# Column statistics of an attention softmax through VectorE's 32x32 transposes, with other banks and queues

### Which function is being tuned?

```python
def attend(q_blk):                       # 8 heads, 2 components c, 128 queries, 1024 keys
    s = jnp.einsum('bqhcd,bkhcd->bhcqk', q_blk, k, preferred_element_type=jnp.float32)
    p = jax.nn.softmax(s, axis=-1)       # over the keys
    a = p[:, :, 0] - lam * p[:, :, 1]
    return jnp.einsum('bhqk,bkhe->bqhe', a.astype(v.dtype), v)

def conv_ffn(h, w_up, conv_w, conv_b, w_down):
    u = dwconv3(h @ w_up, conv_w) + conv_b
    gate, val = jnp.split(u, 2, axis=-1)
    return (jax.nn.silu(gate) * val) @ w_down
```

### Which lines change?

The folded column maxima and sums (now padded to 288 columns, 9 blocks of 32) are transposed in 32 x 32 blocks by VectorE, so that lane i of each quadrant of 32 partitions holds the statistics of column 32j+i, and reduced to 9 numbers for each lane. For the sums, a product with a 0/1 matrix that is 1 where two lanes have the same place in their quadrants adds the four quadrants. For the maxima, the 9 numbers are first placed in four column groups, one for each quadrant (36 columns), so that the product only gathers them, and VectorE takes their maximum. A second 32 x 32 transpose of the 9 numbers, repeated 32 times, gives the row for all partitions in SBUF. The reciprocal is taken of 9 columns instead of 268. T falls away; M comes one part later than T came and D one part later than before. Up projections take three bank pairs, the residuals of the later stages four banks instead of two, x's first three tiles are issued from ScalarE's queue, and in the final norm the sum of the two halves is folded into the bias of the logarithm and the first half is stored from ScalarE's queue.

```diff
-        def k_step(h, before, turned, spread, after):
-            return (before + ["T"] + turned + ["M"] + spread
-                    + [("k", h, range(0, 6)), "D", ("k", h, range(6, KT))] + after)
+        def k_step(h, before, spread, after):
+            return before + ["M"] + spread + [("k", h, range(0, 7)), "D", ("k", h, range(7, KT))] + after
...
-            k_step(2, [("v", 0, 4, range(0, 6))], [("v", 0, 4, range(6, 7))], [("v", 0, 4, range(7, KT))], []),
+            k_step(2, [("v", 0, 4, range(0, 7))], [("v", 0, 4, range(7, KT))], []),
...
-            return bank(O_BANK[m] if s == 0 else m % 2)[:, 0:W - 2 * s]
+            return bank(O_BANK[m] if s == 0 else (0, 1, 6, 7)[m % 4])[:, 0:W - 2 * s]
...
-            load_x(0)
             load_wk_part(1, slice(0, WK_FIRST), wk_first_landed[1])
-            load_x(1)
             load_wk_part(0, slice(WK_FIRST, D), wk_landed[0])
-            load_x(2)
             load_wk_part(1, slice(WK_FIRST, D), wk_landed[1])
...
-            def turn_max(h):
-                pe.wait_ge(max_made, h + 1)
-                for i in range(3):
-                    ins = pe.transpose(bank(6)[0:MAX_ROWS, i * P:(i + 1) * P],
-                                       colmax[:, i * MAX_ROWS:(i + 1) * MAX_ROWS], ident)
...
-            def spread_sum(h):
-                pe.wait_ge(expsum_made, h + 1)
-                pe.matmul(bank(6, N2), ones[:, :], expsum[:, :], start=True, stop=True).then_inc(sum_spread, 1)
+            def gather_max(h):
+                pe.wait_ge(max_placed, h + 1)
+                pe.matmul(bank(6, QUADS * BLOCKS), lanes, placed[:, :], start=True, stop=True
+                          ).then_inc(max_gathered, 1)
+
+            def gather_sum(h):
+                pe.wait_ge(part_made, 2 * h + 2)
+                pe.matmul(bank(7, BLOCKS), lanes, part[:, :], start=True, stop=True).then_inc(sum_gathered, 1)
...
-                    if p > 1:
-                        pe.wait_ge(raw_made, (l * FT + p - 1) * 2)
+                    if p > 2:
+                        pe.wait_ge(raw_made, (l * FT + p - 2) * 2)
...
-                    b = 2 + 2 * (p % 2)
+                    b = 2 + 2 * (p % 3)
...
+            for kt in range(3):
+                n = S // len(x_landed[kt])
+                for i, landed in enumerate(x_landed[kt]):
+                    act.dma_start(Xr[:, kt, i * n:(i + 1) * n], x_in[kt, :, i * n:(i + 1) * n]).then_inc(landed, 16)
             act.preload_act_table_set("natural_log_exp_and_others")
...
                 act.wait_ge(ss_sum, 1)
-                act.activation(ss[:, 3:4], ss[:, 2:3], ACT.Ln, bias=epsb[:, 0:1], scale=1.0 / D).then_inc(ss_ln, 1)
+                act.wait_ge(ss_made, 2)
+                act.activation(ss[:, 3:4], ss[:, 1:2], ACT.Ln, bias=ss[:, 2:3], scale=1.0 / D).then_inc(ss_ln, 1)
...
+                act.wait_ge(final_made[0], 1)
+                act.dma_start(out[:, 0:HALF], Yo[:, 0:HALF]).then_inc(stored, 16)
...
+            def turn_and_reduce(count, col, op):
+                dve.wait_ge(col_made, count)
+                dve.transpose(turned[:, :], col[:, :]).then_inc(col_turned, 1)
+                dve.wait_ge(col_turned, count)
+                dve.tensor_reduce(part[:, :], turned[:, :].rearrange("p (j n) -> p j n", n=SQ), axis=AX_X, op=op
+                                  ).then_inc(part_made, 1)
+
+            def spread_stat(count):
+                dve.wait_ge(stat_made, count)
+                dve.transpose(row[:, :].rearrange("p (j n) -> p j n", n=SQ),
+                              stat[:, :].rearrange("p (j a) -> p j a", a=1).to_broadcast([P, BLOCKS, SQ])
+                              ).then_inc(row_made, 1)
+                dve.wait_ge(row_made, count)
...
-                dve.wait_ge(max_turned, h + 1)
-                wait(dve, max_spread, h)
-                dve.tensor_reduce(mx[0:MAX_ROWS, :], bank(6)[0:MAX_ROWS, 0:3 * P].rearrange("p (c n) -> p c n", c=3),
-                                  axis=AX_X, op=ALU.max).then_inc(mx_made, 1)
-                dve.wait_ge(max_spread, h + 1)
-                dve.tensor_tensor(s[:, :, :], s[:, :, :], over_tiles(bank(7, N2)), ALU.subtract).then_inc(shifted, 1)
+                turn_and_reduce(2 * h + 1, colmax, ALU.max)
+                dve.wait_ge(part_made, 2 * h + 1)
+                dve.tensor_tensor(placed[:, :].rearrange("p (g j) -> p g j", g=QUADS),
...
+                                  ALU.mult).then_inc(max_placed, 1)
+                dve.wait_ge(max_gathered, h + 1)
+                dve.tensor_reduce(stat[:, :], bank(6, QUADS * BLOCKS).rearrange("p (g j) -> p j g", g=QUADS),
+                                  axis=AX_X, op=ALU.max).then_inc(stat_made, 1)
+                spread_stat(2 * h + 1)
+                dve.tensor_tensor(s[:, :, :], s[:, :, :], over_tiles(row[:, 0:N2]), ALU.subtract).then_inc(shifted, 1)
...
-                fold(expsum[:, :], ALU.add, 1).then_inc(expsum_made, 1)
+                fold(expsum[:, 0:N2], ALU.add, 1).then_inc(col_made, 1)
+                turn_and_reduce(2 * h + 2, expsum, ALU.add)
...
-                dve.wait_ge(sum_spread, h + 1)
-                dve.reciprocal(coef[:, :], bank(6, N2)).then_inc(coef_made, 1)
-                dve.wait_ge(coef_made, h + 1)
-                dve.tensor_tensor(s[:, :, :], s[:, :, :], over_tiles(coef[:, :]), ALU.mult).then_inc(weighted, 1)
+                dve.wait_ge(sum_gathered, h + 1)
+                dve.reciprocal(stat[:, :], bank(7, BLOCKS)).then_inc(stat_made, 1)
+                spread_stat(2 * h + 2)
+                dve.tensor_tensor(s[:, :, :], s[:, :, :], over_tiles(row[:, 0:N2]), ALU.mult).then_inc(weighted, 1)
```

More of the change, by code:

```diff
@@ L49 @@
 N2 = 2 * W
-MAX_ROWS = 90
+SQ = 32
+BLOCKS = (N2 + SQ - 1) // SQ
+NB = BLOCKS * SQ
+QUADS = P // SQ
 C_NORM = 0
@@ L60 @@
 C_MASK = C_IDENT + P
-N_CONST = C_MASK + W
+C_LANE = C_MASK + W
+C_QUAD = C_LANE + P
+N_CONST = C_QUAD + QUADS
 UNIT = 3 * D
@@ L106, in build @@
         Q = sb("Q", [P, HEADS, W])
[L107 to L110, removed]
+        colmax = sb("colmax", [P, NB])
+        expsum = sb("expsum", [P, NB])
+        turned = sb("turned", [P, NB])
+        row = sb("row", [P, NB])
+        part = sb("part", [P, BLOCKS])
+        placed = sb("placed", [P, QUADS * BLOCKS])
+        stat = sb("stat", [P, BLOCKS])
         base = (nc.sbuf_base + 63) // 64 * 64
@@ L195, in build @@
         mask = con[:, C_MASK:C_MASK + W]
+        lanes = con[:, C_LANE:C_LANE + P]
         def bank(b, n=HALF):
@@ L233, in build @@
         q_part, q_made = sem("q_part"), sem("q_made")
[L235 to L240, removed]
+        s_done, s_evac, folded, col_made, col_turned, part_made = (sem(n) for n in (
+            "s_done", "s_evac", "folded", "col_made", "col_turned", "part_made"))
+        max_placed, max_gathered, sum_gathered, stat_made, row_made = (sem(n) for n in (
+            "max_placed", "max_gathered", "sum_gathered", "stat_made", "row_made"))
+        shifted, exp_made = sem("shifted"), sem("exp_made")
+        weighted, a_made, av_done, av_evac = (sem(n) for n in (
+            "weighted", "a_made", "av_done", "av_evac"))
         osq_made, oss_done, oln_done, oz_made, y_made = (sem(n) for n in (
@@ L263, in build @@
         ALL = range(KT)
-        def k_step(h, before, turned, spread, after):
-            return (before + ["T"] + turned + ["M"] + spread
-                    + [("k", h, range(0, 6)), "D", ("k", h, range(6, KT))] + after)
+        def k_step(h, before, spread, after):
+            return before + ["M"] + spread + [("k", h, range(0, 7)), "D", ("k", h, range(7, KT))] + after
         V_FIRST = 4
         STEPS = [
-            k_step(2, [("v", 0, 4, range(0, 6))], [("v", 0, 4, range(6, 7))], [("v", 0, 4, range(7, KT))], []),
[L272 to L280, removed]
+            k_step(2, [("v", 0, 4, range(0, 7))], [("v", 0, 4, range(7, KT))], []),
+            k_step(3, [("v", 0, 5, range(0, 7))], [("v", 0, 5, range(7, KT))], []),
+            k_step(4, [("v", 0, 6, range(0, 7))], [("v", 0, 6, range(7, KT))], []),
+            k_step(5, [("v", 0, 7, range(0, 7))], [("v", 0, 7, range(7, KT))], [("av", 0)]),
+            k_step(6, [("av", 1), ("av", 2), ("av", 3)], [("v", 1, 0, range(0, 4))], [("v", 1, 0, range(4, KT))]),
+            k_step(7, [("v", 1, 1, range(0, 7))], [("v", 1, 1, range(7, KT))], []),
+            [("v", 1, 2, range(0, 7)), "M", ("v", 1, 2, range(7, KT)), ("v", 1, 3, ALL),
+             ("v", 1, 4, range(0, 6)), "D", ("v", 1, 4, range(6, KT))],
+            [("v", 1, 5, range(0, 7)), "M", ("v", 1, 5, range(7, KT)), ("v", 1, 6, ALL),
              ("v", 1, 7, ALL), ("ss", 0), ("ss", 1), ("av", 4), "D", ("av", 5), ("av", 6), ("ss", 2),
@@ L433, in _ @@
                 unit(U_DOWN[1] + f, rows_in[f], D)
[L434 to L437, removed]
+            sp.wait_ge(final_made[1], 1)
+            sp.dma_start(out[:, HALF:D], Yo[:, HALF:D]).then_inc(stored, 16)
             sp.wait_ge(stored, 32)
@@ L517, in scores @@
```

(39 more changed lines are left out.)

### Where does the old version spend its time?

The page is one execution under the profiler, slowest core; times in us unless marked ns, Lnnn a source line. Parts: engine busy times, 40 slices in busy tenths (PEclk is TensorE's granted clock), DMA queues, the critical chain, the costliest instruction groups (busy, mean ns, idle before and its releaser), DMA issues.

```text
span 564.6 us, 9607 instructions; the slowest of 8 cores (560.2 to 564.6 us)
## 1 busy us (share of the span) xinstructions
PE 553.1 (98%) x3970; PEld 504.8 (89%) x3970; DVE 340.2 (60%) x614; ACT 206.7 (37%) x359; POOL 52.4 (9%) x65
## 2 busy tenths in 40 slices
PE   7999999999999999999999999999999999999996
PEld 6788978888898888899999999999999999999884
DVE  2679887889889678542455554000343165588893
ACT  3884323334441424233433332001001254454582
POOL 0000000000000000004000000111000300055550
PEclk9999999999999999999999999999999999999999
DMA  7987501121520122069999999999999899644570
GB/s 180 320 203 246 131 0 37 39 74 39 185 75 1 39 55 95 0 197 323 344 335 340 341 337 324 291 341 340 326 335 366 309 279 288 217 150 150 184 227 37
DMA packets 20715, 114.36 MB, mean 203 GB/s; under 512 B 2624, under 2 KB 4288, under 8 KB 11456
## 3 DMA queue, kind: packets, MB, share of 16 engines
q1 hardware_dynamic: 20672, 113.76, 63.3%
HBM read 109.03 MB, written 0.52 MB: 194 GB/s over the span
## 4 chain that ended last, share of the span: by engine, by line
PE 84%; DVE 5%; DMA 5%; ACT 3%; SPq 1%; issue 1%; DVEq 0%
PE PS L694 36%; PE PS L443 12%; PE PS L502 11%; PE PS L673 10%; PE PS L562 3%; PE PS L630 3%; PE PS L529 3%; DMA rot<-rot 2%; DMA Xr<-x 2%; PE PS L732 2%; PE PS L733 2%; PE PS L731 2%; DVE Xr L1055 2%; DVE Kb L1116 1%; ACT XGh L819 1%; ACT Xr L803 1%
## 5 line engine op out<-in xcount | busy, mean ns | idle before, releaser
L694 PE MATMUL PS<-XG,ring 128*128 128x134 f32 (+2 forms) x1792 | 204.6, 276 | 1.2 <-issue 1.1
L694 PEld LDWEIGHTS PS<-XG,ring 128*128 128x128 f32 x1792 | 203.4, 190 | 1.9 <-issue 1.9
L1227 DVE SCALAR_TENSOR_TENSOR T<-raw,par,T 128x132 f32<-128x132 f32 (+1 forms) x176 | 68.8, 438 | 10.3 <-ACT T L952 7.6
L952 ACT ACTIVATE T<-raw,par 128x132 f32<-128x132 f32 (+1 forms) x88 | 41.8, 491 | 48.2 <-DVE raw L1215 48.2
L1215 DVE TENSOR_TENSOR raw<-PS,Rm 128x134 f32<-128x134 f32 (+1 forms) x88 | 24.5, 291 | 57.7 <-PE PS L694 43.1
L673 PE MATMUL PS<-H,ring 128*128 128x132 f32 (+1 forms) x480 | 54.7, 276 | 0.5 <-DVE XO L1196 0.5
L673 PEld LDWEIGHTS PS<-H,ring 128*128 128x128 f32 x480 | 54.2, 190 | 0.8 <-issue 0.8
L502 PE MATMUL PS<-Wvh,XGh 128*128 128x512 f32 x128 | 52.4, 410 | 0.0
L502 PE MATMUL PS<-Wvh,XGl 128*128 128x512 f32 x128 | 50.1, 391 | 0.0
L502 PE MATMUL PS<-Wvl,XGh 128*128 128x512 f32 x128 | 50.0, 391 | 0.0
L443 PE MATMUL PS<-XGh,Wkh 128*128 128x512 f32 x128 | 44.0, 405 | 2.1 <-ACT Wkh L822 1.9
(11 more groups left out here) (131 smaller groups left out, 727.9 us busy)
## 6 DMA issues: line engine op xcount, KB each, us to landing
ring<-up SPq DMA_DIRECT2D x44, 1024.0 KB, 24.0
ring<-cin SPq DMA_DIRECT2D x8, 1536.0 KB, 38.2
ring<-down SPq DMA_DIRECT2D x8, 1408.0 KB, 28.2
ring<-rows SPq DMA_DIRECT2D x22, 512.0 KB, 4.2
Wvr<-wv SPq DMA_DIRECT2D x4, 1024.0 KB, 13.8
rot<-rot SPq DMA_DIRECT2D x32, 128.0 KB, 2.3
Xr<-x SPq DMA_DIRECT2D x6, 512.0 KB, 13.0
Wkr<-wk SPq DMA_DIRECT2D x6, 512.0 KB, 3.9
```

Source lines behind the costliest of these rows:

```text
L694: ins = pe.matmul(bank(b)[:, 0:W - 2 * s], ring[u % SLOTS][:, c:c + P], XG[:, kt, own(s)], start=kt == 0, stop=kt == KT - 1)
L952: act.activation(T[p % 2][kind][:, 0:n - 2], raw[p % 2][kind][:, 1:n - 1], ACT.Identity, bias=ffn_col(l, p, kind, 3), scale=ffn_col(l, p, ...
L1227: dve.scalar_tensor_tensor(out=t, in0=raw[p % 2][kind][:, off:off + n - 2], scalar=ffn_col(l, p, kind, c), in1=t, op0=ALU.mult, op1=ALU.ad ...
```

### How long did it take before?

| | |
|---|---|
| time, median of 3 runs | 566.32 us (565.8 to 566.83) |
| profiled execution, its own time | 566.42 us |
| its span on the slowest core | 564.6 us (cores: 560.2 to 564.6) |
| TensorE busy (PE) | 553.1 us, 98% |
| TensorE's weight load busy (PEld) | 504.8 us, 89% |
| VectorE busy (DVE) | 340.2 us, 60% |
| ScalarE busy (ACT) | 206.7 us, 37% |
| TensorE on the chain that ended last | 84% |
| TensorE waiting for the scaled first weights (line 822) | 1.9 us, once |
| TensorE waiting for the folded maxima (line 1143) | 1.0 us, once |
| TensorE's down products waiting for residuals (line 1196) | 0.5 us, twice |

### Did it help?

The edit saved 0.91% of the run time.

The changed kernel takes 561.63 us, the kernel before 566.83 us in the same rounds: ratio 0.9909, 95% interval 0.9891 to 0.9928, so 4.1 to 6.2 us less, 5.2 us at the middle. Times are medians of all runs; ratios leave out the runs that fell into a slower state of the chip (one of five of the changed kernel, 596.9 us). The profiled execution took 561.04 us; its span is 559.2 us on the slowest core (555.2 to 559.2 over the cores).

A forecast was written before the change was run, and what follows sets the result against it. TensorE was taken to bound the kernel, busy 553.1 of 564.6 us. Sum: 566.3 - 5.8 (statistics) + 0.8 (stalls) - 0.8 (start) - 0.4 (tail) = 560.1 us, 8 times in 10 between 557.8 and 563.8 us.

The forecast's parts named there:

- cheaper statistics: Attention stage, column maxima and sums on TensorE: cheaper products save about 5.8 us over eight heads.
- stalls: Attention stage: TensorE waiting for VectorE's added work, 0.8 us allowed in all, mostly in head 0.
- The products were priced well: Each head's maxima and sums: 1.17 us of TensorE products before, two products of 0.45 us together after.
- VectorE has to keep up: Before the maxima's product: about 1.1 us of added VectorE work, about balanced by slack and a product 0.7 us later.
- the part behind the sums: Behind the sums: a nine-column reciprocal replaces one of 1.83 us and pays for both transposes; nothing new should wait.
- The strongest way to the other side: VectorE transposes take about 1 us, TensorE stalls 1 us more per head, time near 568 us; chance of slower 0.07.
- The banks save nothing: Three bank pairs and four residual banks: no gain, as TensorE waits only 0.5 us in total for evictions.
- The start: Kernel start: issuing x about a microsecond earlier may give 0.8 us, part of which the transfers give back.
- The tail: Final norm and stores: without an addition and with two queues storing, about 0.4 us gained.

### Why the prediction came out 1.5 us low, step by step

The forecast was 560.1 us: 5.8 us saved by cheaper statistics, 0.8 us lost to stalls, and 0.4 and 0.8 us gained in tail and start, 6.2 us in all. Measured were 561.63 us and 5.2 us less in all; the other 0.5 us of the miss is the kernel before, which took 566.83 us in the same rounds and not 566.3. **The main cause is the column statistics: put into the old kernel alone they save 2.8 us (ratio 0.9951); the bank changes alone save 1.3 us (0.9977).** Together that makes 0.9928, and the whole change measured 0.9909 within 0.9891 to 0.9928. What remains between them, 1.1 us at the middle, may come from x's queue, the tail, the parts acting together or the noise; the times don't settle which. That the total came so near is in part luck: the statistics, priced at 5.0 us with their stalls, gave 2.2 us less than that, and the banks, priced at nothing, gave 1.3 us.

**The products were priced well.** The forecast put the old three products of a head's maxima and sums at 1.17 us and the two new ones at 0.45 us. In the chain of the changed kernel, in the head whose product of the maxima (L538) starts at 187.91 us; L543 is the product of the sums, L505 and L446 belong to the value and key projections (start, length):

```profile
187.91 0.29 PE PS L538 x2
188.20 0.78 PE PS L505 x3
188.97 9.53 PE PS L446 x42
198.50 0.32 PE PS L543 x2
```

The 0.32 us of L543 hold a wait: the view of that line shows its weight load idle for VectorE in five heads, 1.7 us in all, though the list of TensorE's waits doesn't name it. With one 1.22 us instruction of VectorE cut to 0.18 us in each of six heads (the rotation of the keys left out there), the same two steps read:

```profile
186.87 0.30 PE PS L538 x2
...
197.49 0.12 PE PS L543 x2
```

That is 0.42 us together, and a head fell from 19.93 us before to 19.24 us: 0.69 us, 5.5 us over eight heads against 5.8 forecast. (A part of the 0.30 us may still be waiting, as the weight load of that product still stood idle for VectorE.)

**"VectorE has to keep up" was mis-sized, and this is the step that failed.** The forecast compared the new instructions with the slack in front of one product, balanced them, allowed 0.8 us of stalls, and took the part behind the sums as paid for by the cheaper reciprocal. But from the first scores to the first up projection, 5.5 us of cheaper products became 2.9 us (190.6 to 187.7 us), so 2.6 us were lost, not 0.8, and not mostly in head 0. 2.3 us of them came back when VectorE was relieved of 1.04 us a head, in an instruction that lies behind the maxima and not in front of them. From one product of the maxima to the next, the stretches from head 1 to 2, 2 to 3 and 3 to 4 fell by 0.6, 0.6 and 0.3 us then and the three behind by 0.1 to 0.2 us each (medians of the cores): 2.0 us, the other 0.3 us lying ahead of head 0's product, where nothing was changed. The sum over a whole head shows it: VectorE was busy 17.81 of 19.93 us before, and 18.77 of 19.86 us after. The remaining 1.09 us are the turn-around at the product of the maxima (0.50 us) and the short pauses between 22 instructions. So VectorE alone needs 19.86 us for a head, more than the 19.24 us in which TensorE went through it, and became the limit in heads 1 to 3. The chain of the changed kernel shows it plainly, from the end of head 1's weights (L1196, L1198) through the folds of head 2's maxima (L1154 to L1158), their transpose, reduction and placing (L1136, L1138, L1165) to the product (start, length):

```profile
114.35 2.40 DVE Sc L1196
...
116.78 1.33 DVE A L1198
118.11 1.20 DVE A L1154
119.33 0.73 DVE A L1156
120.08 0.45 DVE colmax L1158
120.55 0.49 DVE turned L1136
...
121.07 0.47 DVE part L1138
121.55 0.21 DVE placed L1165
...
121.81 0.42 PE PS L538 x2
```

The fold of head 2 starts when VectorE is through with head 1, not when the scores are there. The parts were priced well: a transpose 0.48 us for 0.45, a reduction 0.45 us, the small multiply 0.20 us, the reciprocal 0.22 us instead of 1.83. Of the Trainium skill, the page "Vector Engine (DVE) Microarchitecture Reference", section "The reshape front-end and per-opcode configuration", says that the 32 x 32 transpose sustains one element per cycle per lane; the trace agrees as far as it goes, since 288 columns take 0.48 us where an ordinary operation of 268 columns takes 0.44. The strongest way to the other side, transposes of 1 us and a time near 568 us, was not what happened.

**"The banks save nothing" was wrong, by 1.3 us.** The forecast read TensorE's waits for evictions as 0.5 us in all. In the chain of the kernel before stand two more, put down to no engine, among the up projections (L694):

```profile
518.40 0.52 issue
518.92 3.81 PE PS L694 x32
522.74 0.58 issue
```

Its page has 1.9 us of such idle time at their weight loads:

```profile
L694 PEld LDWEIGHTS PS<-XG,ring 128*128 128x128 f32 x1792 | 203.4, 190 | 1.9 <-issue 1.9
```

The two in the chain lie in the last up projections, where the elementwise work takes 4.4 us a tile (ScalarE also makes a row's high part there; in the chain of the changed kernel VectorE's three operations of a tile start at 514.33, 518.72 and 523.13 us) and TensorE 3.6 (64.56 us for 18 tiles in the chain): evictions fall behind, and with more banks TensorE goes on. With three pairs that stage took 78.8 instead of 80.7 us, and the four residual banks took 0.5 us from each of two projections. Then TensorE reached the row products earlier and waited 1.4 us for GpSimd, whose low parts of the weight rows come one for each tile and then at 2.4 to 2.7 us each: the stage behind grew by 1.6 us. This loss was removed by giving GpSimd 11 instead of 13 of those parts: the row products took 32.4 instead of 34.1 us. The whole kernel's ratio, 0.9892 (0.9870 to 0.9914) instead of 0.9909, agrees, but the intervals overlap.

**The start gave no gain that the trace shows, and the times leave one open.** The forecast was 0.8 us for issuing x earlier. The changed kernel's timeline, where ScalarE issues x (L809) at 0.75 us instead of SyncE at 1.64; L816 scales x, L819 rounds the first weights, L446 is the first key product:

```profile
0.75 2.42 ACTq L809 DMA_DIRECT2D Xr<-x  x5
...
6.59 0.72 ACT L816 ACTIVATE XGh<-Xr,par 128x512 fp32r<-128x512 f32 x1 [2.10 <-DMA Xr<-x]
...
9.46 0.42 ACT L819 ACTIVATE Wkh<-Wkr 128x256 fp32r<-128x256 f32 x1 [2.15 <-DMA Wkr<-wk]
...
9.92 0.50 PE L446 MATMUL PS<-XGh,Wkh 128*128 128x512 f32 x1 [1.00 <-ACT Wkh L819]
```

x's first half is scaled at 6.59 us, but the first weights land late, and on this core TensorE starts at 9.92 us, as it did at 9.85 us on the slowest core before. Over the cores the first product came 0.7 us earlier, the first value product 0.4 us later. With x back on SyncE's queue the ratio was 0.9931 (0.9914 to 0.9948) instead of 0.9909 (0.9891 to 0.9928): at the middle 1.2 us in favour of the early x, with overlapping intervals. So the times lean to the 0.8 us that were forecast, the traces show nothing that gives them, and the worth stays open.

**The tail gave almost nothing, against 0.4 us forecast.** The last steps of the chain (start, length), from the square of the final norm to the last product, before and after:

```profile
559.31 0.70 ACT Yo L979 x2
...
560.79 0.75 DVE Yo L1279
```

```profile
553.96 0.70 ACT Yo L976 x2
...
555.37 0.75 DVE Yo L1301
```

From the square to the last product 1.48 us became 1.41 us, and from there to the end of the span 3.81 us (564.6 less 560.79) became 3.83 us. The addition that fell away had taken 0.17 us of the chain, and pauses took back more than half of that.

### What carries over to other kernels?

When work moves from the limiting engine to another, add up the other engine's whole period in the loop, with its pauses and turn-arounds, and compare it with the new, shorter period; slack in front of one wait is not enough. Read waits of TensorE also from its weight loads and from "issue" in the chain, as the list of its products' waits leaves some out and names no engine for others. And after a stage becomes shorter, look at what the next stage had ready only just in time: here 1.6 of the 3.2 us that the banks gained were lost to GpSimd's rate, and in that stage a change of one constant brought them back.

### What did the runs show of the hardware?

With the key weights' low parts (128 x 1024, two inputs) moved to GpSimd, the ratio to the kernel before went from 0.9909 to 1.0124: a VectorE fold with two inputs in SBUF took 2.53 us instead of 0.44 while GpSimd's 2.40 us instruction ran, and a fold of 0.72 us took 2.78 us in another head. The two ended 0.29 and 0.58 us after GpSimd's instruction, so in some 2.2 us beside it each got through about 0.15 us of its work: VectorE all but stood still until GpSimd was through. The Trainium skill's page "SBUF — State Buffer", section "Who interferes with whom", says that a VectorE instruction with two SBUF inputs contends with a GpSimd instruction that reads SBUF, that the ports they share are an exclusive lock, and that the order of issue decides who blocks. The trace agrees: both folds started after GpSimd's instruction (103.30 after 103.14 us, 79.77 after 78.79), and the GpSimd instruction that started within an earlier VectorE fold (78.79, in a fold from 78.46 to 79.73 us) took 3.18 us instead of 2.40.

In the same run TensorE waited four times for the product of the maxima, 1.9 to 2.5 us each. The granted clock was 0.92, a mix of 2.4 and 1.2 GHz, in the stretches around three of these waits (78 to 100, 100 to 121 and 143 to 165 us) and 1.00 around the fourth, which adds to their price: 42 key products behind one of them took 11.10 us instead of 9.55.

A transpose in 32 x 32 blocks whose input repeats each of nine columns 32 times takes as long (0.48 us) as one of 288 different columns.
